# The last row block of the feed forward: two quarters of the inner units in one PSUM sum

## The chip, the cores and the metric

The kernel runs on all 8 cores of one Trainium2 chip. Each core computes one half (2048 positions) of one of the 4 sequences and shares nothing with the others. The metric is the device time in microseconds of the slowest core. PE is TensorE (matmul), PEld its weight load, DVE VectorE, ACT ScalarE, POOL GpSimd; SP issues transfers.

## The reference, cut to what matters

```python
h = concat([meta, x])                              # 16 learned positions ahead of 4096
z = rms_norm(h, norm_mix_g)
...                                                # convolution group and S5 group, both from z
h = h + mixed @ w_out
z = rms_norm(h, norm_ffn_g)
h = h + square(relu(z @ w_ff1)) @ w_ff2            # 1024 -> 4096 -> 1024
return rms_norm(h, norm_final_g)[:, N_META:, :]
```

The change touches the last two lines only: the feed forward and the final norm.

## The kernel before, in words

The order of work is written out by hand, one instruction stream for each engine (`tensor_program`, `scalar_program`, `vector_program`, `gpsimd_program`, `sync_program`). `sig(name, key)` marks that an instruction is done, `at(name, key)` is the point that another waits for.

After the two mixers, `h` holds the core's 2048 rows in float32 as 16 tiles of 128 rows x 1024 columns, and `zf` the normed rows, transposed, in bf16. The feed forward is cut two ways: the 4096 inner units into 8 quarters of 512 (`fc`, 0 to 7; the source speaks of quarters for each of the eight), and the rows into 4 blocks of 512 (`b`, 0 to 3, tiles 4b to 4b+3). A pair of the two is a step; there are 32, in the order step = 4 fc + b. The weights of a quarter, `w1c` and `w2c`, lie in two buffers each, and POOL loads the next quarter's (`load_w`) at the first step of a quarter.

A step has two parts on PE:
- `hidden(step, f)`, line 515, for f = 0 to 3: 8 matmuls each into banks 2, 3, 0, 1. ACT takes the relu to `rl` (line 756), POOL squares it to `hid[step % 2]` (line 1280).
- `ffn_out(step)`, line 532: for the 4 tiles and the 2 halves of 512 columns an output `n`, a sum of 4 matmuls in bank 4 + n % 4, with `hid` as the weights loaded. DVE adds it from PSUM to `h` (line 787), and PE waits for the addition of output n - 4 before it takes the bank again.

PE runs `hidden(step + 1)` ahead of `ffn_out(step)`, so that ACT and POOL have the time of an output part to make `hid`. After the last step's hidden part two output parts follow each other.

In the last quarter (steps 28 to 31) a tile is finished when both its outputs are added. ACT then takes the sum of squares (line 773, for tile 15 in two halves, line 778) and the root (line 780), and DVE the reciprocal and the scaling (`final_norm`, lines 1166 and 1171; tile 15 in halves, line 1175). DVE's queue has the norm of tile t - 2 behind the second addition of tile t, and the norms of tiles 14 and 15 at the very end. SP writes each tile out when its norm is done, ACT the last half tile.

Of the kernel before, what the change touches and what calls it, by code (L numbers as in the profile page):

```python
# [17 lines left out]
class Counts:  # L18
# [32 lines left out]
def _emit(nc, known):  # L51
    root = ExitStack()
    K = Counts(nc, root, known)
    sig, at, so_far = K.sig, K.at, K.so_far
# [25 lines left out]
    pb = [root.enter_context(nc.psum_tensor("p_pb%d" % i, [128, 512], F32)) for i in range(8)]  # L80
# [15 lines left out]
    def sb(name, shape, dt, off):  # L96
        return nc.alloc_sbuf_tensor_at("s_" + name, list(shape), dt, offset=off)
# [96 lines left out]
    w2c = [sb("w2c%d" % i, [128, 4, D], BF16, ZS + 16384 * i) for i in range(2)]  # L194
    hid = [sb("hid%d" % i, [128, 4, 512], BF16, (SG, UST)[i]) for i in range(2)]
# [14 lines left out]
    YB = [(0, 1), (6, 7)]  # L210
    OPB = [(0, 1), (2, 3), (6, 7)]
    STK = ["st0"] * 16 + ["st1"] * 4 + ["st2"] * 12

    def zt_by_act(n):
        return n % 2 == 1 or n < 7
# [38 lines left out]
    def tensor_program(T):  # L254
# [237 lines left out]
        def transposes2(t):  # L492
            T.wait_ge(*at("z2", t))
            T.wait_ge(*(at("glu_sg", (3, t)) if t < 2 else at("zf", t - 2)))
            pbv = pb[4 + t % 2][:].bitcast(BF16)
            for k in range(8):
                i = T.transpose(pbv[:, k * 128:(k + 1) * 128], zt2[t % 2][:, k * 128:(k + 1) * 128], ident[:])  # L497
            i.then_inc(*sig("z2T", t))

        def hidden(step, f):  # L500
            fc, b = step // 4, step % 4
            if b == 0 and f == 0:
                T.wait_ge(*at("w1_in%d" % (fc % 2), fc))
            if step == 0:
                if f == 0:
                    T.wait_ge(*at("zf", 3))
                    T.wait_ge(*at("resid", (13, 1)))
                if f == 2:
                    T.wait_ge(*at("resid", (15, 1)))
            else:  # L510
                T.wait_ge(*at("relu", (step - 1, f)))
                if fc == 0 and f == 0:
                    T.wait_ge(*at("zf", 4 * b + 3))
            for k in range(8):
                mm = T.matmul(pb[(2 + f) % 4][:, :], w1c[fc % 2][:, k, f * 128:(f + 1) * 128], zf[:, k, b * 512:(b + 1) * 512],  # L515
                              start=(k == 0), stop=(k == 7))
            mm.then_inc(*sig("h_mm", (step, f)))

        def ffn_out(step):
            fc, b = step // 4, step % 4  # L520
            if b == 0:
                T.wait_ge(*at("w2_in%d" % (fc % 2), fc))
            T.wait_ge(*at("hid", (step, 3)))
            for ti in range(4):
                for half in range(2):
                    n = 8 * step + 2 * ti + half
                    if n == 0:
                        T.wait_ge(*at("zf", 15))
                    if n >= 4:
                        T.wait_ge(*at("acc", n - 4))  # L530
                    for f in range(4):
                        mm = T.matmul(pb[4 + n % 4][:, :], hid[step % 2][:, f, ti * 128:(ti + 1) * 128], w2c[fc % 2][:, f, half * 512:(half + 1) * 512],  # L532
                                      start=(f == 0), stop=(f == 3))
                    mm.then_inc(*sig("o_mm", n))

        WB_AT = {7: (0,), 8: (1, 2), 9: (3,), 11: (4,), 12: (5, 6), 17: (7,), 19: (8, 9), 20: (10,), 21: (11,), 23: (12, 13), 24: (14,)}
        for n in range(NT):
# [33 lines left out]
        for t in range(16):  # L571
            if t + 2 < 16:
                outproj(t + 2)
            else:
                hidden(0, 2 * (t - 14))
                hidden(0, 2 * (t - 14) + 1)
            transposes2(t)
        for step in range(32):
            if step + 1 < 32:
                for f in range(4):  # L580
                    hidden(step + 1, f)
            ffn_out(step)


    def scalar_program(A):
# [174 lines left out]
        for step in range(32):  # L760
            if step + 1 < 32:
                for f in range(4):
                    relu(step + 1, f)
            if step < 28:
                continue
            for ti in range(4):
                t = 4 * (step - 28) + ti
                s4 = ss[t % 4]
                if t >= 4:
                    A.wait_ge(*at("fin", t - 4))  # L770
                if t < 15:
                    A.wait_ge(*at("acc", 8 * step + 2 * ti + 1))
                    A.activation(sq2[:], h[:, t, :], AF.Square, accum_out=s4[:, 0:1]).then_inc(*sig("h_sq", ("f", t)))
                    A.wait_ge(*at("h_sq", ("f", t)))
                else:
                    for half in range(2):
                        A.wait_ge(*at("acc", 8 * step + 2 * ti + half))
                        A.activation(sq2[:, half * 512:(half + 1) * 512], h[:, t, half * 512:(half + 1) * 512], AF.Square, accum_out=s4[:, 3 * half:3 * half + 1]).then_inc(*sig("h_sq", ("f", t, half)))
                    A.wait_ge(*at("f_sum"))
                A.activation(s4[:, 1:2], s4[:, 0:1], AF.Sqrt, bias=epst[:, 0:1], scale=1.0 / D).then_inc(*sig("h_rms", ("f", t)))  # L780
# [4 lines left out]
    def vector_program(V):  # L785
        def tt(o, a, b, op):
            return V.tensor_tensor(o, a, b, op=op)  # L787
# [386 lines left out]
                cs = slice(512 * half, 512 * half + 512)  # L1174
                V.scalar_tensor_tensor(h[:, t, cs], h[:, t, cs], s4[:, 2:3], gfin[:, cs], op0=ALU.mult, op1=ALU.mult).then_inc(*sig("fin", (t, half)))

        for n in range(256):
            step, ti, half = n // 8, n % 8 // 2, n % 2
            t = 4 * (step % 4) + ti
            V.wait_ge(*at("o_mm", n))  # L1180
            if step >= 4:
                V.wait_ge(*at("acc", n - 32))
            elif n < 32:
                V.wait_ge(*at("h_rstd", 15))
            sl = h[:, t, half * 512:(half + 1) * 512]
            tt(sl, sl, pb[4 + n % 4][:, :], ALU.add).then_inc(*sig("acc", n))
            if step >= 28 and half == 1:
                if t == 15:
                    s4 = ss[t % 4]
                    V.wait_ge(*at("h_sq", ("f", 15, 1)))  # L1190
                    tt(s4[:, 0:1], s4[:, 0:1], s4[:, 3:4], ALU.add).then_inc(*sig("f_sum"))
                if t >= 2:
                    final_norm(t - 2)
# [84 lines left out]
    def gpsimd_program(G):  # L1278
        def tt(o, a, b, op):
            return G.tensor_tensor(o, a, b, op=op)  # L1280
# [65 lines left out]
        def load_w(fc):  # L1346
            if fc == 1:
                G.wait_ge(*at("silu", 15))
            if fc >= 2:
                G.wait_ge(*at("h_mm", (4 * fc - 5, 3)))  # L1350
            G.dma_start(out=w1c[fc % 2][:], in_=w1v[:, :, fc * 512:(fc + 1) * 512]).then_inc(*sig("w1_in%d" % (fc % 2), fc, 16))
            if fc == 1:
                G.wait_ge(*at("z2T", 15))
            if fc >= 2:
                G.wait_ge(*at("o_mm", 32 * (fc - 1) - 1))
            G.dma_start(out=w2c[fc % 2][:], in_=w2v[fc]).then_inc(*sig("w2_in%d" % (fc % 2), fc, 16))

        G.dma_start(out=ident[:], in_=ident_d).then_inc(*sig("ident_in", None, 16))
# [45 lines left out]
        def squared(step, f):  # L1404
            G.wait_ge(*at("relu", (step, f)))
            if f == 0 and step >= 2:
                G.wait_ge(*at("o_mm", 8 * (step - 2) + 7))
            tt(hid[step % 2][:, f, :], rl[f % 2][:], rl[f % 2][:], ALU.mult).then_inc(*sig("hid", (step, f)))

        for f in range(4):  # L1410
            squared(0, f)
        for step in range(32):
            if step % 4 == 0 and step // 4 + 1 < 8:
                load_w(step // 4 + 1)
# [250 lines left out]
```

## Time and profile before

| | |
|---|---|
| runs | 923.36, 925.45, 1007.77 us; median 925.45 |
| the profiled execution | 924.35 us, span of its slowest core 923.2 us |
| spans of the 8 cores in it | 918.6 to 923.2 us |
| busy, of the span | PE 770.8 us, DVE 495.1, ACT 358.5, POOL 396.7 |
| feed forward | about 470 us to the end |
| first of the last 64 output matmuls | 893.46 us |
| end of PE's last matmul | 911.07 us |
| end of the last addition to `h` | 914.95 us |

Times inside the execution are counted from the span's start. A line of the trace in order of time gives the start, the duration, the engine, the source line, what it writes and reads, how many instructions it merges, and in brackets how long the engine had been idle and who released it. Durations of neighbouring DVE instructions overlap a little, so distances between starts tell the pace.

### The profile page before, as it was taken

The numbers are of one execution on the slowest core, as the hardware profiler recorded it, in microseconds if no ns is written. First come the engines' busy times: TensorE is split into PE (matmuls) and PEld (weight loads), VectorE is DVE, ScalarE is ACT, GpSimd is POOL, SyncE is SP. The second block draws the span as 40 slices with busy tenths as digits, with TensorE's granted clock in tenths as the row PEclk, the third lists the DMA queues.
The fourth block names the chain that finished last, engine by engine and source line by source line (L and its number), as shares of the span: only waits on it lengthen the run. The fifth ranks groups of instructions, "written<-read, shape, count | busy, mean of one in ns | idle before, by whom it ended". The sixth has DMA issues, their size and how long they took to land.

```text
span 923.2 us, 14552 instructions; the slowest of 8 cores (918.6 to 923.2 us)
## 1 busy us (share of the span) xinstructions
PE 770.8 (83%) x4515; PEld 386.2 (42%) x4584; DVE 495.1 (54%) x938; ACT 358.5 (39%) x590; POOL 396.7 (43%) x431
## 2 busy tenths in 40 slices
PE   1456667789869991669999999999999999999993
PEld 0233334354335581225544444444444444444441
DVE  5747976837799590326643433443443443443568
ACT  5878976442125445426642112112112112112354
POOL 3777994838899252000043333334233233333130
PEclk9978899899979996789999999999999999999998
DMA  8569875454359889785023240604105050330035
GB/s 242 136 195 239 184 175 120 87 76 59 58 77 100 82 170 150 187 241 183 1 32 60 35 58 0 92 1 70 22 6 87 1 92 1 43 49 1 24 136 206
DMA packets 71947, 87.20 MB, mean 94 GB/s; under 512 B 7584, under 2 KB 55840, under 8 KB 71872
## 3 DMA queue, kind: packets, MB, share of 16 engines
q1 hardware_dynamic: 56752, 66.18, 31.0%
q0 software_dynamic: 14400, 19.76, 14.6%
q8 instruction: 39, 0.64, 0.3%
q14 instruction: 36, 0.29, 0.1%
q10 hardware_dynamic: 720, 0.33, 0.1%
HBM read 86.56 MB, written 19.45 MB: 115 GB/s over the span
## 4 chain that ended last, share of the span: by engine, by line
PE 62%; issue 10%; DVE 9%; ACT 7%; POOL 6%; SPq 4%; DMA 3%; DVEq 0%; ACTq 0%; POOLq 0%
PE p_pb L515 24%; PE p_pb L532 22%; PE p_pb L488 6%; SPq L1483 4%; PE p_pb L365 2%; POOL s_yv L1398 2%; ACT s_zt L591 2%; PE p_pb L287 2%; POOL s_ct L1280 1%; POOL s_cw L1280 1%; DVE s_h L787 1%; PE p_pb L406 1%; ACT s_zt L596 1%; PE p_pb L416 1%; PE p_pb L417 1%
## 5 line engine op out<-in xcount | busy, mean ns | idle before, releaser
L787 DVE TENSOR_TENSOR s_h<-s_h,p_pb 128x512 f32<-128x512 f32 x288 | 194.9, 686 | 260.6 <-PE p_pb L532 248.0
L1280 POOL TENSOR_TENSOR s_hid<-s_rl 128x512 bf16<-128x512 f32 x128 | 132.9, 1042 | 362.8 <-ACT s_rl L756 362.8
L532 PE MATMUL p_pb<-s_w2c,s_hid 128*128 128x512 bf16 x1005 | 225.5, 379 | 4.0 <-DVE s_h L787 3.0
L515 PE MATMUL p_pb<-s_zf,s_w1c 128*128 128x512 bf16 x1002 | 224.9, 379 | 1.2
L756 ACT ACTIVATE s_rl<-p_pb 128x512 f32<-128x512 f32 x128 | 76.0, 596 | 327.4 <-PE p_pb L515 318.0
L532 PEld LDWEIGHTS p_pb<-s_w2c,s_hid 128*128 128x128 bf16 x1024 | 100.0, 98 | 124.6 <-issue 5.1
L515 PEld LDWEIGHTS p_pb<-s_zf,s_w1c 128*128 128x128 bf16 x1024 | 100.0, 98 | 120.2
L287 PE MATMUL p_pb<-s_zsl,s_winu 128*128 128x512 bf16 x243 | 67.6, 425 | 12.2 <-ACT s_ust L612 10.3
L365 PE MATMUL p_pb<-s_zsl,s_winv 128*128 128x512 bf16 x250 | 57.7, 387 | 6.5 <-DVE s_usc L997 4.8
L264 PE MATMUL p_pb<-s_ident,s_zt 128*128 128x128 bf16 (+1 forms) x264 | 25.0, 251 | 44.7 <-ACT s_zt L596 36.0
L596 ACT ACTIVATE s_zt<-s_xt,s_ss 128x1024 bf16<-128x1024 f32 (+1 forms) x33 | 38.0, 1152 | 16.9 <-POOL s_ss L1280 16.9
L287 PEld LDWEIGHTS p_pb<-s_zsl,s_winu 128*128 128x128 bf16 x256 | 26.2, 108 | 42.7 <-issue 24.4
L264 PEld LDWEIGHTS p_pb<-s_ident,s_zt 128*128 128x128 bf16 (+1 forms) x264 | 19.7, 114 | 52.4 <-issue 51.7
L365 PEld LDWEIGHTS p_pb<-s_zsl,s_winv 128*128 128x128 bf16 x256 | 24.9, 99 | 38.7 <-issue 11.2
L488 PE MATMUL p_pb<-s_wout,s_mixc 128*128 128x512 bf16 x125 | 33.6, 387 | 8.0 <-DMA s_mixc<-scr_yc 7.8
L1280 POOL TENSOR_TENSOR s_cw<-s_ct,s_ct 128x1088 bf16<-128x1088 f32 x16 | 39.9, 2495 | 0.6
L470 PE MATMUL p_pb<-s_mixs,s_gluw 128*128 128x512 bf16 x62 | 15.8, 412 | 26.9 <-DMA s_mixs<-scr_ys 26.8
L591 ACT ACTIVATE s_zt<-s_xt 128x1024 bf16<-128x1024 f32 (+1 forms) x33 | 34.5, 1047 | 3.1 <-DMA s_xt<-xl 1.8
L1280 POOL TENSOR_TENSOR s_ct<-s_pwre,s_cmat 128x1088 f32<-128x1088 f32 x16 | 34.4, 2150 | 2.9 <-ACT s_winu L671 1.5
L1280 POOL TENSOR_TENSOR s_ct<-s_pwim,s_cmat 128x1088 f32<-128x1088 f32 x16 | 34.3, 2145 | 0.0
L488 PE MATMUL p_pb<-s_wout,s_mixs 128*128 128x512 bf16 x124 | 33.2, 387 | 0.2
L787 DVE TENSOR_TENSOR s_zf<-p_pb,s_pv 128x1024 bf16<-128x1024 bf16 x16 | 19.6, 1225 | 23.4 <-PE p_pb L497 23.4
(195 smaller groups left out, 956.2 us busy)
## 6 DMA issues: line engine op xcount, KB each, us to landing
s_xt<-xl SPq DMA_DIRECT2D x32, 512.0 KB, 6.1
s_w1c<-w_ff POOLq DMA_DIRECT2D x8, 1024.0 KB, 11.9
s_w2c<-w_ff POOLq DMA_DIRECT2D x8, 1024.0 KB, 11.6
s_h<-xl SPq DMA_DIRECT2D x16, 512.0 KB, 12.3
out<-s_h SPq DMA_DIRECT2D x15, 512.0 KB, 2.6
s_wstv<-w_in SPq DMA_DIRECT2D x4, 1024.0 KB, 8.7
s_kf<-scr_rs SPq DMA_DIRECT2D x8, 384.0 KB, 18.3
s_wstu<-w_in SPq DMA_DIRECT2D x4, 512.0 KB, 11.0
```

What stands on the lines that cost most here:

```text
L264: i = T.transpose(pbv[:, k * 128:k * 128 + nr], ZT[n % 2][:nr, k * 128:(k + 1) * 128], ident[:nr, :nr])
L287: mm = T.matmul(pb[i % 2][:], winu[:, k, c * 128:(c + 1) * 128], zrhs(kind, b, k), start=(k == 0), stop=(k == 7))
L365: mm = T.matmul(pb[VGB[v][half]][:, 0:n], winv[:, k, (1 - half) * 512 + c * 128:(1 - half) * 512 + (c + 1) * 128], zrhs(kind, b, k), start ...
L488: mm = T.matmul(pb[OPB[t % 3][half]][:, :], src[:, k % 4, t * 128:(t + 1) * 128], wout[:, k, half * 512:(half + 1) * 512], start=(k == 0), ...
L515: mm = T.matmul(pb[(2 + f) % 4][:, :], w1c[fc % 2][:, k, f * 128:(f + 1) * 128], zf[:, k, b * 512:(b + 1) * 512], start=(k == 0), stop=(k ...
L532: mm = T.matmul(pb[4 + n % 4][:, :], hid[step % 2][:, f, ti * 128:(ti + 1) * 128], w2c[fc % 2][:, f, half * 512:(half + 1) * 512], start=( ...
L591: A.activation(ZT[n % 2][:nr, :], XT[n % 4][:nr, :], AF.Square, scale=1.0 / 32.0, accum_out=ss[n % 4][:nr, 0:1]).then_inc(*sig("sq", n))
L596: A.activation(ZT[n % 2][:nr, :], XT[n % 4][:nr, :], AF.Identity, scale=ss[n % 4][:nr, 1:2]).then_inc(*sig("z", n))
L756: A.activation(rl[f % 2][:], pb[(2 + f) % 4][:, :], AF.Relu).then_inc(*sig("relu", (step, f)))
L787: return V.tensor_tensor(o, a, b, op=op)
L1280: return G.tensor_tensor(o, a, b, op=op)
L1483: S.dma_start(out=dst[16 * gl:16 * gl + 16, c, :].rearrange("p (t k) -> p t k", t=8), in_=bass.AP(scr[name], c * 128 * 2048 + gl * 128 * 2 ...
```

## The change

Three things. The order of the last 8 steps: the row blocks 0 to 2 take quarter 6 and then quarter 7, and block 3 takes the two at the end (`FF`, a table of the pairs, which all five programs now read). Block 3's outputs in these two last steps: `ffn_out_last` sums the 4 matmuls of quarter 6 and the 4 of quarter 7 in one PSUM sum, so one addition on DVE replaces two; the outputs are now 248 (`OUTS`, with `ON` their numbers), not 256. And the waits follow: a tile's additions wait for the addition of the same tile before, and the loads of a quarter's weights wait for the last step that reads the buffer (`LASTOF`).

```diff
+    FF = [(fc, b) for fc in range(6) for b in range(4)] + [(fc, b) for fc in (6, 7) for b in range(3)] + [(6, 3), (7, 3)]
+    LASTOF = {fc: max(i for i, x in enumerate(FF) if x[0] == fc) for fc in range(8)}
+    OUTS = [(step, ti, half) for step in range(32) if step != 30 for ti in range(4) for half in range(2)]
+    ON = {x: n for n, x in enumerate(OUTS)}
...
+        def out_bank(n):
+            if n >= 4:
+                T.wait_ge(*at("acc", n - 4))
+
+        def out_part(n, step, first, last):
+
+            fc = FF[step][0]
+            ti, half = OUTS[n][1:]
+            for f in range(4):
+                mm = T.matmul(pb[4 + n % 4][:, :], hid[step % 2][:, f, ti * 128:(ti + 1) * 128], w2c[fc % 2][:, f, half * 512:(half + 1) * 512],
+                              start=first and f == 0, stop=last and f == 3)
+            if last:
+                mm.then_inc(*sig("o_mm", n))
...
+        def ffn_out_last():
+
+            T.wait_ge(*at("hid", (30, 3)))
+            for n in range(240, 244):
+                out_bank(n)
+                out_part(n, 30, True, False)
+            T.wait_ge(*at("hid", (31, 3)))
+            for n in range(240, 248):
+                if n >= 244:
+                    out_bank(n)
+                    out_part(n, 30, True, False)
+                out_part(n, 31, False, True)
...
-        for step in range(32):
-            if step + 1 < 32:
-                for f in range(4):
-                    hidden(step + 1, f)
+        for step in range(30):
+            for f in range(4):
+                hidden(step + 1, f)
             ffn_out(step)
+        for f in range(4):
+            hidden(31, f)
+        ffn_out_last()
...
-            if step < 28:
+            fc, b = FF[step]
+            if fc < 7:
                 continue
             for ti in range(4):
-                t = 4 * (step - 28) + ti
+                t = 4 * b + ti
...
-        for n in range(256):
-            step, ti, half = n // 8, n % 8 // 2, n % 2
-            t = 4 * (step % 4) + ti
+        before = {}
+        for n, (step, ti, half) in enumerate(OUTS):
+            fc, b = FF[step]
+            t = 4 * b + ti
...
-                G.wait_ge(*at("h_mm", (4 * fc - 5, 3)))
+                G.wait_ge(*at("h_mm", (LASTOF[fc - 2], 3)))
```

The order on PE, where the hidden part of step 31 has ended and the last outputs begin. `hid_165` is that of step 30, `hid_166` that of step 31, `w2c_163` holds quarter 6 and `w2c_164` quarter 7. Before:

```order
L532 MATMUL p_pb<-s_w2c_164,s_hid_165 128x512 [waits hid,acc]
L532 MATMUL p_pb<-s_w2c_164,s_hid_165 128x512 x3
L532 MATMUL p_pb<-s_w2c_164,s_hid_165 128x512 [waits acc]
L532 MATMUL p_pb<-s_w2c_164,s_hid_165 128x512 x3
...
L532 MATMUL p_pb<-s_w2c_164,s_hid_166 128x512 [waits hid,acc]
L532 MATMUL p_pb<-s_w2c_164,s_hid_166 128x512 x3
```

The first four of these rows make two outputs; six more outputs of step 30 follow, and then step 31's eight. With the change:

```order
L533 MATMUL p_pb<-s_w2c_163,s_hid_165 128x512 [waits hid,acc]
L533 MATMUL p_pb<-s_w2c_163,s_hid_165 128x512 x3
...
L533 MATMUL p_pb<-s_w2c_164,s_hid_166 128x512 [waits hid]
L533 MATMUL p_pb<-s_w2c_164,s_hid_166 128x512 x15
L533 MATMUL p_pb<-s_w2c_163,s_hid_165 128x512 [waits acc]
L533 MATMUL p_pb<-s_w2c_163,s_hid_165 128x512 x3
L533 MATMUL p_pb<-s_w2c_164,s_hid_166 128x512 x4
```

Sixteen matmuls of quarter 6 stand ahead of the first that reads step 31's `hid` (before, 32 did), sixteen of quarter 7 complete four outputs, and each of the last four outputs takes eight matmuls in a row.

The order on DVE behind it, the end of its queue, before (with the change it reads the same, with other line numbers; only the run of plain additions ahead of the first norm is 190 long instead of 198):

```order
L787 TENSOR_TENSOR s_h<-s_h,p_pb 128x512 [waits o_mm,acc] x198
L1166 RECIPROCAL s_ss_54<-s_ss_54 128x1 [waits h_rms]
L1171 SCALAR_TENSOR_TENSOR s_h<-s_h,s_ss_54,s_gfin 128x1024 [waits h_rstd,gfin_in]
L787 TENSOR_TENSOR s_h<-s_h,p_pb 128x512 [waits o_mm,acc] x2
...
L787 TENSOR_TENSOR s_h<-s_h,p_pb 128x512 [waits o_mm,acc] x2
L787 TENSOR_TENSOR s_ss_57<-s_ss_57 128x1 [waits h_sq]
L1166 RECIPROCAL s_ss_55<-s_ss_55 128x1 [waits h_rms]
L1171 SCALAR_TENSOR_TENSOR s_h<-s_h,s_ss_55,s_gfin 128x1024 [waits h_rstd]
```

The norms stand at the same distance from the end of the queue in both; the eight additions that go are taken from ahead of the first of them, as the tiles of blocks 0 to 2 are finished a step earlier.

## Rows read from the trace of the kernel before

**Rows 1.** The page: span, and DVE's additions in the groups of instructions.

```profile
span 923.2 us, 14552 instructions; the slowest of 8 cores (918.6 to 923.2 us)
L787 DVE TENSOR_TENSOR s_h<-s_h,p_pb 128x512 f32<-128x512 f32 x288 | 194.9, 686 | 260.6 <-PE p_pb L532 248.0
```

**Rows 2.** Windows: length, busy PE, PEld, DVE, ACT, POOL; PE clock, DMA share, GB/s.

```profile
893.00:900.00 7.00, 6.95 (x33) 3.20 (x33) 4.96 (x8) 3.55 (x6) 3.72 (x4) 1.00 0.33 133
900.00:912.00 12.00, 8.07 (x35) 2.87 (x33) 11.58 (x19) 6.31 (x15) 0.00 (x0) 1.00 0.44 177
```

**Rows 3.** PE in order of time, step 31's hidden part and the last outputs.

```profile
886.55 7.07 PE L515 MATMUL p_pb<-s_zf,s_w1c 128*128 128x512 bf16 x31
893.46 7.07 PE L532 MATMUL p_pb<-s_w2c,s_hid 128*128 128x512 bf16 x31
901.21 1.89 PE L532 MATMUL p_pb<-s_w2c,s_hid 128*128 128x512 bf16 x8 [0.68 <-DVE s_h L787]
903.87 1.89 PE L532 MATMUL p_pb<-s_w2c,s_hid 128*128 128x512 bf16 x8 [0.77 <-DVE s_h L787]
...
909.18 1.89 PE L532 MATMUL p_pb<-s_w2c,s_hid 128*128 128x512 bf16 x8 [0.77 <-DVE s_h L787]
```

**Rows 4.** DVE in order of time, steps 29 to 31.

```profile
880.84 0.69 DVE L787 TENSOR_TENSOR s_h<-s_h,p_pb 128x512 f32<-128x512 f32 x1 [4.61 <-PE p_pb L532]
...
890.54 1.28 DVE L1171 SCALAR_TENSOR_TENSOR s_h<-s_h,s_ss,s_gfin 128x1024 f32<-128x1024 f32 x1
894.66 0.69 DVE L787 TENSOR_TENSOR s_h<-s_h,p_pb 128x512 f32<-128x512 f32 x1 [2.83 <-PE p_pb L532]
895.52 0.69 DVE L787 TENSOR_TENSOR s_h<-s_h,p_pb 128x512 f32<-128x512 f32 x1 [0.18 <-PE p_pb L532]
896.13 0.15 DVE L1166 RECIPROCAL s_ss<-s_ss 128x1 f32<-128x1 f32 x1
...
897.73 1.27 DVE L787 TENSOR_TENSOR s_h<-s_h,p_pb 128x512 f32<-128x512 f32 x2
898.92 0.15 DVE L1166 RECIPROCAL s_ss<-s_ss 128x1 f32<-128x1 f32 x1
899.18 1.29 DVE L1171 SCALAR_TENSOR_TENSOR s_h<-s_h,s_ss,s_gfin 128x1024 f32<-128x1024 f32 x1
900.38 1.28 DVE L787 TENSOR_TENSOR s_h<-s_h,p_pb 128x512 f32<-128x512 f32 x2
...
913.67 1.28 DVE L787 TENSOR_TENSOR s_h<-s_h,p_pb 128x512 f32<-128x512 f32 x2
915.88 0.16 DVE L787 TENSOR_TENSOR s_ss<-s_ss 128x1 f32<-128x1 f32 x1 [0.93 <-ACT s_sq L778]
```

**Rows 5.** Loads of quarter 7 on POOL, PE's steps 27, times to landing.

```profile
798.80 0.95 POOL L1351 DMA_DIRECT2D s_w1c<-w_ff  x1
804.40 0.75 POOL L1356 DMA_DIRECT2D s_w2c<-w_ff  x1 [4.65 <-PE p_pb L532]
831.29 7.07 PE L515 MATMUL p_pb<-s_zf,s_w1c 128*128 128x512 bf16 x31
...
852.01 7.07 PE L532 MATMUL p_pb<-s_w2c,s_hid 128*128 128x512 bf16 x31
...
s_w1c<-w_ff POOLq DMA_DIRECT2D x1, 1024.0 KB, 10.9
...
s_w2c<-w_ff POOLq DMA_DIRECT2D x8, 1024.0 KB, 11.6
```

**Rows 6.** ACT in order of time, the relus of step 31.

```profile
891.90 1.07 ACT L756 ACTIVATE s_rl<-p_pb 128x512 f32<-128x512 f32 x2
893.82 0.60 ACT L756 ACTIVATE s_rl<-p_pb 128x512 f32<-128x512 f32 x1 [0.85 <-POOL s_hid L1280]
894.82 0.60 ACT L756 ACTIVATE s_rl<-p_pb 128x512 f32<-128x512 f32 x1 [0.40 <-POOL s_hid L1280]
```

**Rows 7.** POOL in order of time, the squares of step 31.

```profile
892.68 4.04 POOL L1280 TENSOR_TENSOR s_hid<-s_rl 128x512 bf16<-128x512 f32 x4 [10.94 <-ACT s_rl L756]
```

**Rows 8.** Windows about an idle PE ahead of the output projection, columns as in rows 2.

```profile
354.00:378.00 24.00, 1.38 (x3) 0.39 (x4) 0.00 (x0) 6.44 (x14) 0.75 (x1) 0.50 1.00 174
378.00:384.00 6.00, 6.00 (x24) 2.50 (x23) 1.89 (x3) 3.71 (x5) 0.00 (x0) 0.80 0.34 90
```

More of the change, by code:

```diff
@@ L500, in hidden @@
         def hidden(step, f):
-            fc, b = step // 4, step % 4
+            fc, b = FF[step]
             if b == 0 and f == 0:
@@ L517, in hidden @@
             mm.then_inc(*sig("h_mm", (step, f)))
+        def out_bank(n):
[9 more added lines that the diff above has]
+                mm.then_inc(*sig("o_mm", n))
         def ffn_out(step):
-            fc, b = step // 4, step % 4
+            fc, b = FF[step]
             if b == 0:
@@ L525, in ffn_out @@
                 for half in range(2):
-                    n = 8 * step + 2 * ti + half
+                    n = ON[step, ti, half]
                     if n == 0:
                         T.wait_ge(*at("zf", 15))
-                    if n >= 4:
-                        T.wait_ge(*at("acc", n - 4))
-                    for f in range(4):
-                        mm = T.matmul(pb[4 + n % 4][:, :], hid[step % 2][:, f, ti * 128:(ti + 1) * 128], w2c[fc % 2][:, f, half * 512:(half + 1) * 512],
-                                      start=(f == 0), stop=(f == 3))
-                    mm.then_inc(*sig("o_mm", n))
+                    out_bank(n)
+                    out_part(n, step, True, True)
+        def ffn_out_last():
[6 more added lines that the diff above has]
+                if n >= 244:
+                    out_bank(n)
+                    out_part(n, 30, True, False)
+                out_part(n, 31, False, True)
         WB_AT = {7: (0,), 8: (1, 2), 9: (3,), 11: (4,), 12: (5, 6), 17: (7,), 19: (8, 9), 20: (10,), 21: (11,), 23: (12, 13), 24: (14,)}
@@ L577, in tensor_program @@
             transposes2(t)
-        for step in range(32):
-            if step + 1 < 32:
-                for f in range(4):
-                    hidden(step + 1, f)
+        for step in range(30):
+            for f in range(4):
+                hidden(step + 1, f)
             ffn_out(step)
+        for f in range(4):
+            hidden(31, f)
+        ffn_out_last()
     def scalar_program(A):
@@ L763, in scalar_program @@
                     relu(step + 1, f)
-            if step < 28:
+            fc, b = FF[step]
+            if fc < 7:
                 continue
             for ti in range(4):
-                t = 4 * (step - 28) + ti
+                t = 4 * b + ti
                 s4 = ss[t % 4]
@@ L771, in scalar_program @@
                 if t < 15:
-                    A.wait_ge(*at("acc", 8 * step + 2 * ti + 1))
+                    A.wait_ge(*at("acc", ON[step, ti, 1]))
                     A.activation(sq2[:], h[:, t, :], AF.Square, accum_out=s4[:, 0:1]).then_inc(*sig("h_sq", ("f", t)))
@@ L776, in scalar_program @@
                     for half in range(2):
-                        A.wait_ge(*at("acc", 8 * step + 2 * ti + half))
+                        A.wait_ge(*at("acc", ON[step, ti, half]))
                         A.activation(sq2[:, half * 512:(half + 1) * 512], h[:, t, half * 512:(half + 1) * 512], AF.Square, accum_out=s4[:, 3 * half:3 * half + 1]).then_inc(*sig("h_sq", ("f", t, half)))
@@ L1175, in final_norm @@
                 V.scalar_tensor_tensor(h[:, t, cs], h[:, t, cs], s4[:, 2:3], gfin[:, cs], op0=ALU.mult, op1=ALU.mult).then_inc(*sig("fin", (t, half)))
-        for n in range(256):
-            step, ti, half = n // 8, n % 8 // 2, n % 2
-            t = 4 * (step % 4) + ti
+        before = {}
+        for n, (step, ti, half) in enumerate(OUTS):
+            fc, b = FF[step]
+            t = 4 * b + ti
             V.wait_ge(*at("o_mm", n))
-            if step >= 4:
-                V.wait_ge(*at("acc", n - 32))
-            elif n < 32:
+            if (t, half) in before:
+                V.wait_ge(*at("acc", before[t, half]))
+            else:
                 V.wait_ge(*at("h_rstd", 15))
+            before[t, half] = n
             sl = h[:, t, half * 512:(half + 1) * 512]
             tt(sl, sl, pb[4 + n % 4][:, :], ALU.add).then_inc(*sig("acc", n))
-            if step >= 28 and half == 1:
+            if fc == 7 and half == 1:
                 if t == 15:
@@ L1354, in load_w @@
             if fc >= 2:
-                G.wait_ge(*at("o_mm", 32 * (fc - 1) - 1))
+                G.wait_ge(*at("o_mm", ON[LASTOF[fc - 2], 3, 1]))
             G.dma_start(out=w2c[fc % 2][:], in_=w2v[fc]).then_inc(*sig("w2_in%d" % (fc % 2), fc, 16))
@@ L1406, in squared @@
             if f == 0 and step >= 2:
-                G.wait_ge(*at("o_mm", 8 * (step - 2) + 7))
+                G.wait_ge(*at("o_mm", ON[step - 2, 3, 1]))
             tt(hid[step % 2][:, f, :], rl[f % 2][:], rl[f % 2][:], ALU.mult).then_inc(*sig("hid", (step, f)))
@@ L1412, in gpsimd_program @@
         for step in range(32):
-            if step % 4 == 0 and step // 4 + 1 < 8:
-                load_w(step // 4 + 1)
+            if FF[step][1] == 0 and FF[step][0] + 1 < 8:
+                load_w(FF[step][0] + 1)
             if step + 1 < 32:
```

## The prediction

> **What bounds the kernel now.** I read first the page of the profile for the whole span, then the windows of its last stretches, then PE, DVE, ACT and POOL in order of time from 880 us on. The page gives 256 + 32 = 288 additions of PSUM to `h` on DVE, 0.686 us each, for a DVE that has time to spare over the whole feed forward [rows 1]. So what the change is worth must be read at the end. There the balance turns: in 893 to 900 us PE is busy all the time, in 900 to 912 us it is busy 8.07 of 12 us and DVE 11.58 of 12, both with TensorE granted its full clock, 1.00, which is the 2.4 GHz level [rows 2]. The order of time shows why. PE runs the hidden part of step 31, then 64 output matmuls, steps 30 and 31, with nothing between; a matmul costs (893.46 - 886.55) / 32 = 0.216 us from start to start, a sum of four 0.864 us. From 901.21 on PE stops ahead of every eighth matmul, four times in all, for 0.68 to 0.77 us, released by DVE [rows 3]. DVE in that time repeats one pattern: two additions (1.28 us together), a reciprocal, one scaling of a finished 128x1024 tile, and again, with a period of 900.38 - 897.73 = 2.65 us against the 1.73 us in which PE makes the two sums of a tile [rows 4]. So DVE sets the pace from 901 us on, the four PSUM banks of the outputs stay full, and the last addition ends 913.67 + 1.28 = 914.95 us, almost 4 us after PE's last matmul (909.18 + 1.89 = 911.07) [rows 3, 4]. After it come the last square, three scalings and the last write, in a fixed chain to the end at 923.2.
>
> **The change, part by part.**
> *Reordered blocks.* Steps 24 to 31 were (6,0..3), (7,0..3); now (6,0..2), (7,0..2), (6,3), (7,3). Every step has 32 + 32 matmuls as before, no transfer is added. The final norms of blocks 0 to 2 come one step (13.8 us) earlier: the four-norm load of before's steps 29 and 30 now lies on 28 and 29. In step 29 of before this load, eight additions and four norms, takes DVE from 880.84 to 890.54 + 1.28 = 891.82, and it is over ahead of the next step's first addition at 894.66; PE shows no pause there [rows 3, 4]. I cost this at nothing; its cover is the 6.9 us of hidden matmuls between two output steps, and without that cover it would cost what DVE costs PE now, 3.6 us a step (next part).
> The weights of quarter 7 are wanted one step earlier. POOL issues both loads where it did, after step 23. w1 is issued at 798.80 and lands 10.9 us later, at 809.7; it is now wanted at step 27's hidden part, 831.29: 21.6 us to spare. w2 is issued at 804.40; even at the page's 11.6 us it is there at 816.0 and wanted at 852.01 [rows 5]. Nothing.
> *Eight additions less, and other spacing.* In the last two steps the sums of block 3 run over eight matmuls, so 8 additions replace 16. Now the timing, with T = 893.46, the start of the first of the 64 matmuls. PE first puts 16 matmuls of quarter 6 in four banks, then completes these with 16 of quarter 7, then takes eight in a row for each of the last four. From before's first sum (matmul 4 starts 893.46 + 3 x 0.216 = 894.11, addition at 894.66) an addition starts 0.55 us after the start of the last matmul of its sum. Without a stop of PE the sums end with matmuls 20, 24, 28, 32, 40, 48, 56, 64, so the additions may start at 898.11, 898.98, 899.84, 900.71, 902.43, 904.16, 905.89, 907.61.
> DVE's side, with its own measured steps: two additions closely in a row take 1.20 us to the reciprocal (898.92 - 897.73), and reciprocal and scaling 1.46 us to the next addition (900.38 - 898.92) [rows 4]. The queue of DVE still is addition, addition, norm of the tile two back. So: 898.11, 898.98, norm 10 from 899.59; 901.05, 901.66, norm 11; 903.71, then 904.32, norm 12; 906.37, and the last at 907.61, when its sum is there, 0.6 us after DVE could (906.37 + 0.61 = 906.98; 0.61 from the addition at 895.52 to the reciprocal at 896.13). It ends at 908.30.
> Before's ended at 914.95, so the gain is 914.95 - 908.30 = 6.65 us. Of this 3.6 us is PE, that ends 907.06 + 0.38 = 907.44 and not 911.07; the rest is DVE's queue of 914.95 - 911.07 = 3.88 us behind PE that shrinks to 0.86. What follows the last addition has the same instructions in the same order (the half square, the sum at 915.88, that is 0.93 us after it, norms 13, 14, 15, last write) and is left as it is.
> *The added wait.* Matmul 17 is the first that needs step 31's `hid`; before, it was matmul 33. It would start at 893.46 + 16 x 0.216 = 896.91. ACT gets to step 31's relus at 891.90 only, behind the squares of step 29, and POOL squares them from 892.68 to 896.72 in one piece of four [rows 6, 7]. A release by DVE shows what passes on: the first addition at 900.38 is over at about 901.07 (0.69 us) and PE goes on at 901.21, 0.14 us later [rows 3, 4]. So `hid` would release PE at 896.86, 0.05 us ahead of its need. Cost: zero by these rows; bound above one more square of POOL, 1.04 us (its four take 4.04 and run end to end, so a slip by one place costs that), below zero. I take zero, since the row is of the very instructions concerned. Behind the waiting matmul stands all the rest of PE's queue, and DVE behind that, so what it waits is lost one to one.
> *The clock.* A pause is where a rule speaks against the change. The four pauses of before, 0.68 to 0.77 us, left the granted clock at 1.00 [rows 2, 3]. The Trainium skill, TensorE: Matmul & The Clock Gate, section "A second HAM failure mode: psum-queue depth-cycling", says that cycling through PSUM banks with short idles between groups can make the clock swing between half and full; by it the pause ahead of matmul 17 could bring half clock. This trace does not agree: its clock stays at 1.00 through four such pauses. By the rule the time would be that of the last rival below, by the row nothing changes.
>
> **The sum** against the profiled execution, 924.35 us with a span of 923.2: 924.35 - 6.65 = 917.7 us. That execution lies between the lowest of the runs shown (923.36) and their median (925.45), so the same sum from the median would be 918.8. The second limit, DVE alone, gives nearly the same: its last pair would end at 906.37 + 1.28 = 907.65, below 908.30, so PE's end decides, with 0.65 us between the two.
>
> **Rivals.**
> *DVE stays the bound, or `hid` is late.* Either eats part of the gain. If DVE's additions still queue, I bound the loss by one more period of its pattern, 2.65 us [rows 4]; if matmul 17 waits a whole square, 1.04 us. For it: the margins are 0.6 and 0.05 us only. Against: every duration is from the same instructions, and DVE loses 8 of 16 additions. Time 918.7 to 920.4.
> *The change does not do what it says:* DVE's backlog enters from before, as in step 29 of before the norms end at 891.82; if the norms of blocks 0 to 2 were to back up into the last step, DVE would do all it does now less 8 additions, 4.9 us, but start 3.5 us later, and the gain would be 1.4 us: 922.9. It needs the load of a step above its 13.8 us; the row says 11.0.
> *More is gained:* the same work, with no pause on PE or with an earlier start elsewhere. The whole tail of three norms is untouched and steps 0 to 23 are the same, so I have no place for more than the spread between executions, about 1 us: 916.5.
> *Slower:* TensorE falls to half clock at matmul 17. From 354 to 378 us PE did 3 matmuls and the grant fell to 0.50, and when it came back 24 matmuls ran in 6 us at a mean of 0.80 [rows 8], so the fall exists. The 48 matmuls left would each cost 0.432, 48 x 0.216 = 10.4 us more, and the time would be 917.7 + 10.4 = 928.1. It decides against the change as soon as more than 6.65 / 0.216 = 31 of them run so. For it speaks only that a new pause stands there; against it that pauses of 0.77 us cost no clock [rows 2, 3]. The Trainium skill's page named above would have it.
>
> **How the numbers follow.** The forecast, 6 to 7.5 us less: 0.78. Late `hid` or DVE still the bound: 0.12. Little gain: 0.05. More: 0.02. Half clock, or something else that makes it slower: 0.03. The predicted time is the forecast's, 917.7. The range: downwards it reaches to the case of more gain, 916.5, less 1 us of spread between executions (923.36, 924.35 and 925.45 are 1 us apart), 915.5; upwards to the bound of late `hid` and DVE, 920.4, and half of that spread, 921.0; the 918.8 from the median lies in it. Left out are little gain and half clock, and the ends of the others. A measurement of this kernel can tell about 2%, 18.5 us, from no change; none of the cases reaches it: faster 0.01, within 0.98, slower 0.01.
>
> **What will show it.** Right: PE without a pause over the 64 matmuls, or one under 0.1 us ahead of the 17th, and its end 13.8 to 14 us after the first starts (before 17.6); 280 additions on L787's successor, not 288; the last addition starts 0.55 us after PE's last matmul starts; ahead of it DVE idles; clock 1.00 to PE's end; from the last addition to the end of the span 8.25 us (923.2 - 914.95), as before. Wrong: a pause released by POOL's `hid` of 0.3 us or more, pauses released by DVE in steps 28 or 29 or after matmul 32, a clock under 1.00 before the last matmul, or a tail after the last addition that is longer, say as its writes are closer together.

## The result, and the profile after

The changed kernel takes 919.45 us in the median of 5 runs (917.95 to 920.88), against 925.45 before. The ratio is 0.994, with a 95% interval from 0.9928 to 0.9952; in a second session it was 0.9925 (0.991 to 0.9939). In some executions of every kernel the cores of one die, or of both, show a lower granted clock and take longer, and all ratios here and below leave those executions out. So the change gains 0.5 to 0.9%, 4 to 8 us: clear of the noise, and small. The forecast of 917.7 us, a ratio of 0.9928, lies at the edge of the first interval and inside the second.

The page of the changed kernel, span and DVE's additions, answers to [rows 1]:

```profile
span 918.0 us, 14589 instructions; the slowest of 8 cores (906.9 to 918.0 us)
L818 DVE TENSOR_TENSOR s_h<-s_h,p_pb 128x512 f32<-128x512 f32 x280 | 189.6, 686 | 259.4 <-PE p_pb L533 246.7
```

280 additions of the same 0.686 us, not 288. The profiled execution took 919.0 us. Its slowest core is core 3, so times from the span's start are not to be set beside those of core 6 before. I measure from T, the start of the first of the last 64 output matmuls. PE, DVE and POOL in order of time around T answer to [rows 3, 4, 7]:

```profile
887.94 7.07 PE L520 MATMUL p_pb<-s_zf,s_w1c 128*128 128x512 bf16 x32
894.85 14.07 PE L533 MATMUL p_pb<-s_w2c,s_hid 128*128 128x512 bf16 x64
```

```profile
899.60 0.69 DVE L818 TENSOR_TENSOR s_h<-s_h,p_pb 128x512 f32<-128x512 f32 x1 [6.24 <-PE p_pb L533]
900.46 0.69 DVE L818 TENSOR_TENSOR s_h<-s_h,p_pb 128x512 f32<-128x512 f32 x1 [0.18 <-PE p_pb L533]
...
902.53 1.28 DVE L818 TENSOR_TENSOR s_h<-s_h,p_pb 128x512 f32<-128x512 f32 x2
...
905.18 1.28 DVE L818 TENSOR_TENSOR s_h<-s_h,p_pb 128x512 f32<-128x512 f32 x2
...
907.84 0.68 DVE L818 TENSOR_TENSOR s_h<-s_h,p_pb 128x512 f32<-128x512 f32 x1
909.09 0.69 DVE L818 TENSOR_TENSOR s_h<-s_h,p_pb 128x512 f32<-128x512 f32 x1 [0.57 <-PE p_pb L533]
910.70 0.16 DVE L818 TENSOR_TENSOR s_ss<-s_ss 128x1 f32<-128x1 f32 x1 [0.92 <-ACT s_sq L809]
```

```profile
894.22 4.03 POOL L1313 TENSOR_TENSOR s_hid<-s_rl 128x512 bf16<-128x512 f32 x4 [9.91 <-ACT s_rl L786]
```

PE runs the 64 matmuls in one piece of the view, 14.07 us, where before it took 911.07 - 893.46 = 17.61. DVE, that before fell ever further behind PE, now waits 0.57 us for the last sum, and PE is the releaser. Windows of the same execution, columns as in [rows 2]:

```profile
895.00:902.00 7.00, 7.00 (x34) 3.06 (x32) 2.12 (x4) 1.96 (x3) 3.25 (x4) 1.00 0.08 30
902.00:909.00 7.00, 6.92 (x33) 2.94 (x30) 6.32 (x10) 3.97 (x10) 0.00 (x0) 1.00 0.43 166
```

The granted clock is 1.00 to PE's end. Read on every core of both executions, the distance from T to the end of the span is the sharpest measure of the change: 29.66 to 29.85 us before, 23.03 to 23.16 after, whatever the core's T. The medians over the cores are 29.74 and 23.07, and the difference, 6.7 us, is the gain behind T (29.74 - 23.15 = 6.6 between the two slowest cores).

T itself moves from core to core (888.75 to 893.46 us before, 883.84 to 894.85 after), and with it the total. That spread is there before the steps that the change touches. The lines below have the count of the hidden matmuls (a few records are missing from a trace), their duration in ns (least, median, most), and the start of the first and of the last of them. The first line is before, core 6, the second after, core 3:

```profile
L515 PE MATMUL p_pb<-s_zf,s_w1c x1002: 379/379/379, 464.3 to 893.2; 128*128 128x512 bf16 x167
L520 PE MATMUL p_pb<-s_zf,s_w1c x1024: 379/379/379, 465.7 to 894.6; 128*128 128x512 bf16 x171
```

From the first hidden matmul of the feed forward to the last it is 428.9 us in both. On all 8 cores of both executions the distance is 428.8 or 428.9 us, while the first one starts anywhere from 459.6 to 464.3 us before and from 454.7 to 465.7 after. So the new order neither gains nor costs PE anything ahead of T, and the cores differ by what lies ahead of the feed forward.

### The profile page after: what moved, and what is told of

Read it like the earlier page. It is cut to its first block, busy times and chain, and to the rows that moved or that the text cites. A ratio compares the mean times of both kernels' runs of the same rounds, so it can differ in the third digit from the quotient of the medians.

```text
span 918.0 us, 14589 instructions; the slowest of 8 cores (906.9 to 918.0 us)
## 1 busy us (share of the span) xinstructions
PE 775.4 (84%) x4584; PEld 384.6 (42%) x4584; DVE 488.7 (53%) x930; ACT 358.8 (39%) x590; POOL 396.1 (43%) x431
## 4 chain that ended last, share of the span: by engine, by line
PE 65%; ACT 8%; issue 7%; DVE 6%; DMA 5%; POOL 4%; SPq 4%; ACTq 0%; DVEq 0%; POOLq 0%
PE p_pb L533 24%; PE p_pb L520 24%; PE p_pb L493 5%; SPq L1516 4%; PE p_pb L370 3%; PE p_pb L292 2%; ACT s_zt L621 2%; POOL s_yv L1431 2%; DMA s_xt<-xl 1%; ACT s_wb L649 1%; PE p_pb L411 1%; PE p_pb L421 1%; PE p_pb L422 1%; DMA s_h<-xl 1%; POOL s_cw L1313 1%
## 5 line engine op out<-in xcount | busy, mean ns | idle before, releaser
L818 DVE TENSOR_TENSOR s_h<-s_h,p_pb 128x512 f32<-128x512 f32 x280 | 189.6, 686 | 259.4 <-PE p_pb L533 246.7
L292 PE MATMUL p_pb<-s_zsl,s_winu 128*128 128x512 bf16 x256 | 72.1, 435 | 8.7 <-ACT s_ust L642 8.1
```

Source lines behind the costliest of these rows:

```text
L292: mm = T.matmul(pb[i % 2][:], winu[:, k, c * 128:(c + 1) * 128], zrhs(kind, b, k), start=(k == 0), stop=(k == 7))
```

## The experiments

All tell their distances from T. Ratios are to the kernel before, run in the same session.

**The changed kernel again.**

> The changed kernel again, beside the others on one chip. From the start of the first of the 64 last output matmuls (T) to the end of the span it took 23.15 us, before 29.74. My theory (the gain is all behind T, and is the same in every execution): 23.1 to 23.2 us again, ratio to before 0.993 to 0.995, and a pause of 0.09 us ahead of matmul 17. Rival (part of the gain lies ahead of T, from the reordered blocks): the distance behind T is the same but the ratio is below 0.992.

Measured: ratio 0.9925 (0.991 to 0.9939); T to the end 23.07 to 23.37 us over the cores, PE's 64 matmuls 14.04 to 14.07 us. The gain behind T is the same again. The ratio lies between the two theories, below the 0.993 of the first and not under the 0.992 of the rival, so the totals alone cannot say whether a further us lies ahead of T. The trace can: the 428.9 us from the first hidden matmul to the last, the same before and after, leave no part of the gain there. The rival falls.

**The order alone.**

```diff
-    OUTS = [(step, ti, half) for step in range(32) if step != 30 for ti in range(4) for half in range(2)]
+    OUTS = [(step, ti, half) for step in range(32) for ti in range(4) for half in range(2)]
...
-        for step in range(30):
-            for f in range(4):
-                hidden(step + 1, f)
+        for step in range(32):
+            if step + 1 < 32:
+                for f in range(4):
+                    hidden(step + 1, f)
             ffn_out(step)
-        for f in range(4):
-            hidden(31, f)
-        ffn_out_last()
```

> Only the order of the last eight steps is changed; block 3's two steps keep their 16 sums of four matmuls and 16 additions. Theory A (the order alone takes the four norms out of step 30, so that DVE enters step 31 without a backlog, and the joined sums bring the rest): the additions of step 30 run at PE's pace, those of step 31 at 8.11, 11.04, 13.69 and 16.35 us behind T, the last ends 17.6 behind T (before 21.5, changed kernel 14.9), T to the end 25.9 us; time 3.8 us under before, ratio 0.996, and 2.8 us over the changed kernel. PE pauses by DVE in the last output step only. Theory B (the eight additions less carry the gain, the order nothing): as before, 29.7 us behind T, ratio 1.000.

Measured: ratio 0.9958 (0.9943 to 0.9974), T to the end 25.75 to 25.97 us. PE and DVE of it, in order of time:

```profile
891.13 13.98 PE L533 MATMUL p_pb<-s_w2c,s_hid 128*128 128x512 bf16 x64
```

```profile
896.65 0.69 DVE L816 TENSOR_TENSOR s_h<-s_h,p_pb 128x512 f32<-128x512 f32 x1 [0.17 <-PE p_pb L533]
897.86 2.06 DVE L816 TENSOR_TENSOR s_h<-s_h,p_pb 128x512 f32<-128x512 f32 x3 [0.53 <-PE p_pb L533]
900.10 0.69 DVE L816 TENSOR_TENSOR s_h<-s_h,p_pb 128x512 f32<-128x512 f32 x1 [0.18 <-PE p_pb L533]
900.71 0.15 DVE L1195 RECIPROCAL s_ss<-s_ss 128x1 f32<-128x1 f32 x1
...
907.49 1.28 DVE L816 TENSOR_TENSOR s_h<-s_h,p_pb 128x512 f32<-128x512 f32 x2
```

Theory A holds and B falls. Through step 30 DVE only adds and idles between the sums. Its four norms begin in step 31, and the last addition ends 907.49 + 1.28 - 891.13 = 17.64 us behind T, where 17.6 was expected. So of the 6.7 us the order alone brings 29.74 - 25.86 = 3.9 (medians over the cores) and the joined sums, on top of it, 25.86 - 23.07 = 2.8. The joined sums without the order cannot be run as they are, since the order is what makes block 3's two steps neighbours. One part of the expectation missed: PE does not pause at all (13.98 us for 64 matmuls, start to start 0.216). With no backlog at the start of step 31 the four banks hold DVE's lag to the end, so PE's 3.6 us came back with the order alone.

**An earlier wait.**

```diff
-            for n in range(240, 244):
+            for n in range(240, 242):
                 out_bank(n)
...
-                if n >= 244:
+                if n >= 242:
                     out_bank(n)
```

> The changed kernel, but PE starts only two of the sums (8 matmuls of quarter 6, not 16) ahead of its wait for step 31's hid. Theory (what PE waits there is lost one to one, and the clock stays at 1.00): hid is there 3.54 us behind T as in the changed kernel, matmul 9 was due at 1.73, so PE pauses 1.8 us; the last addition starts 1.72 us later, T to the end 24.9 us, time 1.7 us over the changed kernel, ratio to before 0.996. Rival 1 (DVE would have had the time anyway, the pause is hidden): no longer than the changed kernel. Rival 2 (a pause of this length costs TensorE its clock): the grant falls to 0.50 for a part of the 56 matmuls left, 0.216 us more for each, up to 12 us over.

Measured: ratio 0.9957 (0.9943 to 0.997), T to the end 24.78 to 24.86 us. PE in order of time, and the windows of and after the pause:

```profile
895.95 1.89 PE L533 MATMUL p_pb<-s_w2c,s_hid 128*128 128x512 bf16 x8
899.49 12.25 PE L533 MATMUL p_pb<-s_w2c,s_hid 128*128 128x512 bf16 x56 [1.65 <-POOL s_hid L1313]
```

```profile
896.00:899.50 3.50, 1.85 (x10) 0.67 (x9) 0.00 (x0) 1.19 (x2) 3.35 (x4) 1.00 0.18 73
899.50:912.00 12.50, 12.24 (x56) 5.38 (x56) 8.70 (x14) 5.03 (x11) 0.00 (x0) 1.00 0.25 102
```

PE goes on 899.49 - 895.95 = 3.54 us behind T, and all it waits is lost: 24.83 - 23.07 = 1.76 us. The clock stays at 1.00 behind a pause of 1.65 us, twice the length of those before. Both rivals fall, and with them the slower case of the prediction in this kernel. The Trainium skill's rule on short idles between matmul groups (TensorE: Matmul & The Clock Gate, "A second HAM failure mode: psum-queue depth-cycling") is not borne out here, neither by this single pause nor by the four repeated ones of the kernel before.

**A fifth bank.** Output 244's quarter 6 goes to bank 2 ahead of the wait.

```diff
+    def obank(n):
+        return pb[2] if n == 244 else pb[4 + n % 4]
...
-            for n in range(240, 244):
-                out_bank(n)
+            for n in range(240, 245):
+                if n == 244:
+                    T.wait_ge(*at("relu", (31, 0)))
+                else:
+                    out_bank(n)
...
-                if n >= 244:
+                if n >= 245:
```

> The changed kernel, with a fifth sum started ahead of the wait for step 31's hid: output 244 in bank 2, which step 31's first relu has emptied, so that 20 matmuls of quarter 6 stand ahead, not 16. Theory (the 0.09 us pause ahead of matmul 17 comes from hid and nothing else): no pause over the 64 matmuls, 13.98 us for them and not 14.07, the last addition starts 14.15 us behind T (the first of them), and not 14.24. Rival (the pause is what it costs to take up a bank's unfinished sum again): 0.09 us stays.

Measured: a single run, 916.68 us; T to the end 23.18 to 23.29 us. PE takes 13.98 us for the 64: the pause is gone, so it was `hid`, not the taking up of an unfinished sum. But the last addition did not come earlier:

```profile
897.94 0.69 DVE L824 TENSOR_TENSOR s_h<-s_h,p_pb 128x512 f32<-128x512 f32 x1 [7.02 <-PE p_pb L536]
...
906.19 1.28 DVE L824 TENSOR_TENSOR s_h<-s_h,p_pb 128x512 f32<-128x512 f32 x2
```

The first sum is complete four matmuls later, so DVE starts 5.52 us behind T (T is 892.42), not 4.75, runs its period of 2.66 with no gap, and ends 907.47 - 892.42 = 15.05 us behind T where the changed kernel ends at 14.93. That is the second limit of the prediction, DVE alone: 0.6 us away, and 0.8 us of a later start was enough to reach it. The expected 0.09 us was not gained; 0.1 was lost.

**Relus first.** In the steps with final norms, ACT takes the next step's first two relus ahead of the last tile's square.

```diff
-                for f in range(4):
+                for f in range(2 if step >= 1 and FF[step - 1][0] == 7 else 0, 4):
                     relu(step + 1, f)
...
+                if ti == 3 and step + 2 < 32:
+                    relu(step + 2, 0)
+                    relu(step + 2, 1)
```

> The changed kernel, with the first two relus of the next step ahead of the last tile's square on ACT, in the steps with final norms. Theory (step 31's hid is late because ACT comes to its relus behind step 29's four squares): POOL's burst of squares begins some 2 us earlier, hid is there at least 1 us earlier, no pause ahead of matmul 17. POOL's burst then lies beside DVE's norms 8 and 9; as in the run with the moved norms, where two norms in the burst stretched it from 4.03 to 5.47 us, a norm beside it costs POOL 0.7 us. Rival (POOL's own work or h_mm sets hid, not ACT): hid at 3.4 us behind T as before.

Measured: a single run, 917.97 us. POOL's four squares, in order of time and with their durations in ns (least, median, most), and a norm of DVE beside them (T is 893.89):

```profile
890.47 4.01 POOL L1316 TENSOR_TENSOR s_hid<-s_rl 128x512 bf16<-128x512 f32 x3 [8.30 <-ACT s_rl L786]
894.95 1.04 POOL L1316 TENSOR_TENSOR s_hid<-s_rl 128x512 bf16<-128x512 f32 x1 [0.46 <-ACT s_rl L786]
L1316 POOL TENSOR_TENSOR s_hid<-s_rl x4: 1035/1040/1997, 890.5 to 894.9; 128x512 bf16<-128x512 f32 x4
```

```profile
890.98 1.61 DVE L1205 SCALAR_TENSOR_TENSOR s_h<-s_h,s_ss,s_gfin 128x1024 f32<-128x1024 f32 x1
```

`hid` is complete 2.09 us behind T, not 3.39, and PE does not pause. So ACT's place for the relus sets `hid`. The last addition ends 14.84 us behind T and not 14.93, the 0.09 us of the pause; T to the end is 22.95 to 23.30 us, too wide a spread to show them. Three of the squares take 1.04 us and one, the second, 2.00, beside the norm, which itself took 1.61 us and not 1.28. So the price for POOL was 0.96 us where 0.7 was expected.

**The norms moved.** DVE's queue has norms 9, 10, 11 behind tile 11, nothing behind 12, then 12, 13, 14 behind 13, 14, 15, and the sum of tile 15's squares after norm 14.

```diff
+                for u in {11: (9, 10, 11), 12: (), 13: (12,), 14: (13,), 15: (14,)}.get(t, (t - 2,) if t >= 2 else ()):
+                    final_norm(u)
...
-                if t >= 2:
-                    final_norm(t - 2)
-        final_norm(14)
```

> The changed kernel with another place for the norms in DVE's queue: norms 10 and 11 directly behind the last addition of step 29 (DVE is idle for 6.2 us there), 12 and 13 one tile earlier, 14 ahead of the sum of tile 15's two squares, where DVE idles 0.9 us. Theory (behind PE's end DVE's three norms are the path, 1.46 us each): the last addition starts where it did, 14.24 us behind T, but two norms less stand between it and the last one, at the price of 0.5 us for the sum of squares: T to the end 21.1 us, time 2.0 us under the changed kernel, ratio to before 0.992. Rival (the writes of the tiles or ACT's squares are the path, not DVE): under 0.5 us is gained.

Measured: ratio 0.9912 (0.9894 to 0.9929), T to the end 22.19 to 22.34 us; 0.8 us gained where 2.0 were expected. PE, POOL and DVE in order of time:

```profile
893.55 3.62 PE L533 MATMUL p_pb<-s_w2c,s_hid 128*128 128x512 bf16 x16
898.53 10.52 PE L533 MATMUL p_pb<-s_w2c,s_hid 128*128 128x512 bf16 x48 [1.37 <-POOL s_hid L1312]
```

```profile
892.91 5.47 POOL L1312 TENSOR_TENSOR s_hid<-s_rl 128x512 bf16<-128x512 f32 x4 [9.91 <-ACT s_rl L786]
L1312 POOL TENSOR_TENSOR s_hid<-s_rl x4: 1032/1268/2015, 892.9 to 897.4; 128x512 bf16<-128x512 f32 x4
```

```profile
892.24 1.28 DVE L1202 SCALAR_TENSOR_TENSOR s_h<-s_h,s_ss,s_gfin 128x1024 f32<-128x1024 f32 x1
...
893.70 1.80 DVE L1202 SCALAR_TENSOR_TENSOR s_h<-s_h,s_ss,s_gfin 128x1024 f32<-128x1024 f32 x1
```

DVE's path behind the last addition did shrink, by a little more than expected (from 23.15 - 14.24 to 22.25 - 15.68 us, 2.3 us), so the rival falls. But norms 10 and 11 ran beside POOL's first two squares. Those took 1.51 and 2.02 us, the other two 1.03 each, all four 5.47 us and not 4.03, and the 1.44 us passed to PE's wait, to the last addition and to the end.

**The norms moved, behind `hid`.** Norm 10 waits for step 31's `hid`; 11 to 14 each stand behind the next tile.

```diff
+                for u in {11: (9, 10)}.get(t, (t - 1,) if t >= 12 else (t - 2,) if t >= 2 else ()):
+                    if u == 10:
+                        V.wait_ge(*at("hid", (31, 3)))
+                    final_norm(u)
...
-                if t >= 2:
-                    final_norm(t - 2)
-        final_norm(14)
```

> The moved norms again, but norm 10 waits until step 31's hid is complete, and 11, 12, 13 each stand behind the second addition of the next tile. Theory (the 1.37 us pause ahead of matmul 17 in the run with the moved norms came from norms 10 and 11 running beside POOL's burst, which stretched to 5.47 us): the burst takes 4.03 us again, matmul 17 pauses 0.09 us, the last addition starts 14.24 us behind T, and the end follows 6.57 us after it: T to the end 20.8 us, 2.3 under the changed kernel, ratio to before 0.990. Rival (POOL was late for another reason, or DVE's denser queue delays the last additions): the burst or the last addition's start stays where the moved norms put it, 15.7 us behind T.

Measured: ratio 0.9899 (0.9883 to 0.9914). T to the end was 20.77 and 20.85 us on cores 6 and 7 of the profiled execution; rows are of core 7 (T is 893.95):

```profile
893.31 4.03 POOL L1314 TENSOR_TENSOR s_hid<-s_rl 128x512 bf16<-128x512 f32 x4 [9.91 <-ACT s_rl L786]
```

```profile
897.51 0.16 DVE L1197 RECIPROCAL s_ss<-s_ss 128x1 f32<-128x1 f32 x1 [5.06 <-POOL s_hid L1314]
897.78 1.29 DVE L1202 SCALAR_TENSOR_TENSOR s_h<-s_h,s_ss,s_gfin 128x1024 f32<-128x1024 f32 x1
...
908.18 0.69 DVE L818 TENSOR_TENSOR s_h<-s_h,p_pb 128x512 f32<-128x512 f32 x1 [0.55 <-PE p_pb L533]
```

The burst takes 4.03 us again, the last addition starts 14.23 us behind T, and all came as the theory had it. The pair of runs, norms 10 and 11 beside the burst and the same norms behind it, shows that the two get in each other's way.

**All together,** with the fifth bank and the last root on ACT.

```diff
-                    A.wait_ge(*at("f_sum"))
+                        if half == 0:
+                            A.wait_ge(*at("h_sq", ("f", t, 0)))
+                            A.activation(s4[:, 2:3], s4[:, 0:1], AF.Identity, bias=epst[:, 0:1], scale=1.0 / D).then_inc(*sig("f_bias"))
+                    A.wait_ge(*at("h_sq", ("f", t, 1)))
+                    A.wait_ge(*at("f_bias"))
+                    A.activation(s4[:, 1:2], s4[:, 3:4], AF.Sqrt, bias=s4[:, 2:3], scale=1.0 / D).then_inc(*sig("h_rms", ("f", t)))
+                    continue
```

> As the run with the waiting norm, with the fifth bank, and with the last tile's root taken on ACT from its second half's square, with the first half's square as the bias, so that DVE's sum of the two and two crossings between the engines go. Theory: 0.09 us from the bank, 0.6 us from the root; T to the end 20.1 us, 3.0 under the changed kernel, ratio to before 0.989. Rival (DVE's norm 14 hides ACT's work already): as the run with the waiting norm.

Measured: ratio 0.9913 (0.9897 to 0.9929), T to the end 20.64 to 20.71 us, where 20.1 were expected: hardly better than the run with the waiting norm. As in the run with the fifth bank alone, the last two additions came as a close pair and ended 15.04 us behind T, and ACT's bias then stood in the way of its second square.

**The same without the fifth bank.**

> The moved norms with the wait and the last tile's root on ACT, without the fifth bank. With the fifth bank the last two additions came as a close pair, ended 15.04 us behind T (14.9 in the run with the waiting norm), and ACT's second square had to wait for the first and its bias. Theory (the fifth bank cost that): the last addition starts 14.23 us behind T, 1.25 us after the one before it, so ACT's bias lies in that gap; DVE's last reciprocal starts 16.3 us behind T and not 16.94, T to the end 20.2 us, 0.6 under the run with the waiting norm, ratio to before 0.990 or 0.989. Rival (the root on ACT itself is slower than the sum on DVE): 20.7 us or more.

Measured: ratio 0.9895 (0.9867 to 0.9924), T to the end 20.46 to 20.65 us. The last addition and reciprocal (T is 892.98):

```profile
907.21 0.69 DVE L824 TENSOR_TENSOR s_h<-s_h,p_pb 128x512 f32<-128x512 f32 x1 [0.55 <-PE p_pb L533]
...
909.28 0.15 DVE L1203 RECIPROCAL s_ss<-s_ss 128x1 f32<-128x1 f32 x1
```

They start 14.23 and 16.30 us behind T, as expected. The end comes 0.3 us later than that promised: the last write took 913.5 - 911.03 = 2.5 us from its issue, in the run with the waiting norm 2.15 (912.65 to 914.8); nothing I ran says why. Behind T this version is the shortest, the one with all together next, then the one with the waiting norm; they beat the changed kernel by 2.3 to 2.6 us there. Their ratios cannot be told apart, as the intervals overlap.

## Why the prediction was right, and where a step of it was not

The time, 917.7 us, was forecast as a distance: the last addition ends at 908.30 for T = 893.46, 14.84 us, and 8.25 us follow. Measured: 909.09 + 0.69 - 894.85 = 14.93, and 918.0 - 909.78 = 8.22. The gain behind T was 6.65 by forecast and 6.6 to 6.7 by measure. Point by point:

- **The bound.** That DVE sets the pace behind 901 us stands: once its backlog goes, PE runs through (14.07 us, and 13.98 in four of the experiments).
- **The reordered blocks, "I cost this at nothing".** This step failed as an attribution. The cover held (no pause in steps 27 to 29, all loads in time), but the order was not free of effect: alone it brings 3.9 of the 6.7 us, because it takes four norms out of step 30, where they made the backlog that step 31 starts with. The sum was right since the timing that I wrote under "eight additions less" already had an empty DVE at its start; I gave to the additions what mostly belongs to the order. They bring 2.8 us on top of the order. That the total came out to 0.1 us is thus no evidence for the account of its parts.
- **PE's 3.6 us and DVE's 3 us.** Both sizes hold. PE ended 14.07 us behind T (forecast 13.98, and 13.8 to 14 as its sign of being right), the last addition 0.86 us after it (909.78 - 908.92; forecast 0.86).
- **The added wait, zero by the rows.** `hid` was there 3.40 us behind T and released PE at 3.54 (as the earlier wait measured), not at 3.26 and 3.40. The step that failed is the taking over of a duration from before: 0.09 us was paid. The 0.13 us come in with the order: with the order alone `hid` is complete 3.38 to 3.41 us behind T as well. Before, [rows 7], POOL's long burst was step 31's alone. Now step 28 too has four norms, so step 30's relus and squares come in a burst, and DVE's norm beside it, in step 29, takes 1.42 us:

```profile
880.27 4.03 POOL L1313 TENSOR_TENSOR s_hid<-s_rl 128x512 bf16<-128x512 f32 x4 [10.95 <-ACT s_rl L786]
```

```profile
883.97 1.42 DVE L1202 SCALAR_TENSOR_TENSOR s_h<-s_h,s_ss,s_gfin 128x1024 f32<-128x1024 f32 x1
```

  Each of the 8 cores shows exactly one such norm in each kernel, 3.70 us behind the start of a burst; before, it fell into step 30, too late for step 31's relus (there it held up DVE's own queue by 0.14 us: 897.73 - 896.13 = 1.60 us from the reciprocal to the next addition, 1.46 a tile later). That this norm is what makes the relus 0.14 us late is read from the rows; no run moved it alone.
- **The clock.** 1.00 to PE's end, and also behind the 1.65 us pause of the earlier wait.
- **DVE as the second limit, 0.65 us away.** Right, and reached by the fifth bank.
- **The tail as before.** Right: 8.22 us against 8.25.
- **The range.** It held both medians and every single run of the first session (917.95 to 920.88). The gain in ratio came out as 0.6% and 0.75% with 0.72% forecast; the two us between sum and median are of the size of the spread of T, which the prediction had named by the three totals only. The cores reach T 11 us apart in one execution after the change and 5 before, and the experiments show both widths (6.6 us with the order alone, 13 with the last root moved). All of that is there at the first hidden matmul, 428.9 us ahead of the last one; what spreads the cores ahead of the feed forward is open.

## What to carry to other kernels

A queue that falls behind at the very end costs twice: it holds up the engine that feeds it while its banks are full, and it is still to be worked off after the last matmul. Look first at what else stands in that queue and can be done a step earlier (here 3.9 us, from an order of blocks), then at fewer and longer sums (2.8 us). And when work is moved into an idle stretch, look at what the neighbour engine does there: the idle time was real, and still the move cost 1.4 us of what it brought.

## What the runs showed of the hardware

- A scaling on DVE with both tensors in SBUF, and a square on POOL of a tensor in SBUF, get in each other's way when they overlap: POOL's four squares 5.47 us and not 4.03 beside two scalings (one of them 2.02 us and not 1.04), DVE's scaling 1.42, 1.61 or 1.80 us and not 1.28. In the overlaps looked at, the instruction that started later was the longer one: in the run with the moved norms the scaling at 892.24 us, ahead of the burst at 892.91, kept its 1.28 us and POOL's first square took 1.51; in the changed kernel the scaling at 883.97 us, behind the start of the last square, took 1.42 and the square kept its 1.04. DVE's additions, which read one operand from PSUM, run at 0.686 us throughout. The Trainium skill, SBUF — State Buffer, section "Who interferes with whom", says that a DVE instruction with two SBUF inputs contends with a GpSimd instruction that reads SBUF, since the second input comes over the shared read port; the traces agree, and the page would have told me to look for it before I moved the norms.
- A matmul sum that is left open while three or four other banks are written is taken up again without a measurable cost: 64 matmuls in 13.98 us with five sums open, the same as with the order alone, where each sum is finished before the next begins.
- TensorE's granted clock did not fall behind a pause of 1.65 us after a long busy stretch.
